# Attention front: another place for the third query transposes, the first exponentials and two weight splits

## What was changed

Only the order of instructions within the attention stage changes, on three engines. On TensorE, the transposes of the first eight query heads of token block 0 (`transpose_qk(2)`) stand after the whole projection of these heads for block 1 rather than inside it; two slices of the next projection then stand between them and the first scores, and the next transposes (`transpose_qk(3)`) move by one slice. On ScalarE, the two halves of the second output weight's high part (`split_out`) move behind `qk_out(2)` and behind `probs_out(0)`, and `exps(0)` stands ahead of `qk_out(3)`. On VectorE, the matching low parts move behind `sink_args(0)` and `mask_max(2)`.

```diff
--- ScalarE
                     qk_out(0)
-                    split_out(o + 1, (o + 1) % 2, (0,))
                     qk_out(1)
                     qk_out(2)
                     act.activation(warm[:, :], minus_half[:, :], ACT.Exp)
-                    split_out(o + 1, (o + 1) % 2, (1,))
+                    split_out(o + 1, (o + 1) % 2, (0,))
+                    exps(0)
                     qk_out(3)
-                    exps(0)
                     exps(1)
                     sink_exps(0)
                     probs_out(0)
+                    split_out(o + 1, (o + 1) % 2, (1,))
                     exps(2)
                     probs_out(1)
--- VectorE
                     split_in(u + 2, (u + 2) % 2, (3,))
-                    split_out(o + 1, (o + 1) % 2, (0,))
                     rope_products(3)
                     mask_max(0)
                     mask_max(1)
                     sink_args(0)
-                    split_out(o + 1, (o + 1) % 2, (1,))
+                    split_out(o + 1, (o + 1) % 2, (0,))
                     rope_products(4)
                     mask_max(2)
+                    split_out(o + 1, (o + 1) % 2, (1,))
                     mask_max(3)
--- TensorE
                     queries(1, 1, range(0, HALF))
                     transpose_qk(1)
-                    queries(1, 1, range(HALF, HALF + 2))
+                    queries(1, 1, range(HALF, KD))
                     transpose_qk(2)
-                    queries(1, 1, range(HALF + 2, KD))
+                    queries(2, 0, range(0, 2))
                     score(0)
                     score(1)
-                    queries(2, 0, range(0, HALF + 1))
+                    queries(2, 0, range(2, HALF))
                     transpose_qk(3)
-                    queries(2, 0, range(HALF + 1, KD))
+                    queries(2, 0, range(HALF, KD))
```

## The program it belongs to

```python
qkv = h @ w_qkv                                  # 16 query heads, 4 key and 4 value heads of 64
q, k = apply_rope(q, cos, sin), apply_rope(k, cos, sin)
s = jnp.einsum('bnqkgd,bnskd->bnkgqs', qb, kw).astype(jnp.float32) * scale
s = jnp.where(mask, s, jnp.finfo(jnp.float32).min)
p = jax.nn.softmax(jnp.concatenate([s, sink], axis=-1), axis=-1)[..., :-1]
o = jnp.einsum('bnkgqs,bnskd->bnqkgd', p, vw).reshape(B, S, N_Q_HEADS * HEAD_DIM)
return o @ w_o                                   # added to the residual x
```

## Baseline

| what | value |
|---|---|
| time, median of 3 runs (lowest to highest) | 924.43 us (924.32 to 925.01) |
| the profiled execution: its time, its span in the trace | 925.67 us, 923.4 us |
| TensorE matmuls busy | 912.8 us, 99% of the span |
| VectorE busy | 742.8 us, 80% |
| ScalarE busy | 444.4 us, 48% |
| GpSimd busy | 27.9 us, 3% |
| the chain of work that ended last, share on TensorE | 96% |

### One profiled run, no edit

How to read it: one execution, slowest core, us unless ns; L and a number is a source line. 1 busy time by engine, 2 the same in 40 slices (tenths; PEclk the granted TensorE clock), 3 DMA queues, 4 the chain that set the end, 5 groups by cost and what they waited for, 6 DMA issues and landing times.

```text
span 923.4 us, 12980 instructions
## 1 busy us (share of the span) xinstructions
PE 912.8 (99%) x4172; PEld 755.2 (82%) x4172; DVE 742.8 (80%) x1319; ACT 444.4 (48%) x621; POOL 27.9 (3%) x53
## 2 busy tenths in 40 slices
PE   8999999999999999999999999999999999999997
PEld 6888888888888888888888888888788888888885
DVE  6988888768987988888889878887866689788884
ACT  6453544455434534435355353444666473544433
POOL 1000000000000000000010000000411000000000
PEclk9999999999999999999999999999999999999999
DMA  8766574446743674655457656475520188565631
GB/s 295 254 196 214 164 223 158 160 146 252 263 163 110 212 230 152 220 188 184 148 169 247 209 171 221 154 221 187 179 94 19 49 283 264 162 217 168 204 115 46
DMA packets 122101, 168.83 MB, mean 183 GB/s; under 512 B 8588, under 2 KB 98772, under 8 KB 122068
## 3 DMA queue, kind: packets, MB, share of 16 engines
q1 hardware_dynamic: 121792, 168.09, 55.6%
q10 hardware_dynamic: 276, 0.30, 0.1%
HBM read 167.31 MB, written 1.05 MB: 182 GB/s over the span
## 4 chain that ended last, share of the span: by engine, by line
PE 96%; DMA 1%; DVE 1%; ACT 1%; issue 0%; POOL 0%; SPq 0%; POOLq 0%; ACTq 0%
PE acc L1219 31%; PE proj L1203 20%; PE proj L1204 20%; PE proj L1205 20%; PE tp L1256 1%; PE proj L1280 1%; DMA raw_in<-in_w_ff_in 1%; DMA raw_in<-in_attn_w_qkv 1%; PE acc L1412 1%; PE acc L1438 1%; PE proj L1412 1%; PE tp L1438 1%; PE tp L1269 1%; DVE in_lo L773 0%; ACT scratch L646 0%
## 5 line engine op out<-in xcount | busy, mean ns | idle before, releaser
L1203 PE MATMUL proj<-in_hi,xT_hi 128*128 128x512 f32 x840 | 329.3, 392 | 0.2 <-issue 0.2
L1205 PE MATMUL proj<-in_hi,xT_lo 128*128 128x512 f32 x840 | 327.0, 389 | 0.0
L1204 PE MATMUL proj<-in_lo,xT_hi 128*128 128x512 f32 x840 | 326.8, 389 | 0.0
L773 DVE TENSOR_TENSOR in_lo<-raw_in,in_hi 128x1024 fp32r<-128x1024 f32 x208 | 246.2, 1224 | 38.1 <-ACT in_hi L460 37.9
L460 ACT ACTIVATE in_hi<-raw_in 128x1024 fp32r<-128x1024 f32 x208 | 209.1, 1051 | 12.6 <-DMA raw_in<-in_w_ff_in 3.9
L845 DVE STREAM_TRANSPOSE scratch<-gated 32x128 f32<-32x128 f32 x640 | 193.4, 302 | 8.3
L1203 PEld LDWEIGHTS proj<-in_hi,xT_hi 128*128 128x128 f32 x840 | 157.7, 188 | 33.4 <-issue 0.8
L1205 PEld LDWEIGHTS proj<-in_hi,xT_lo 128*128 128x128 f32 x840 | 157.7, 188 | 32.9
L1204 PEld LDWEIGHTS proj<-in_lo,xT_hi 128*128 128x128 f32 x840 | 157.7, 188 | 32.5 <-issue 0.2
L509 ACT ACTIVATE hT_hi<-scratch 128x512 fp32r<-128x512 f32 x40 | 25.4, 634 | 258.8 <-DVE scratch L845 258.8
L780 DVE TENSOR_TENSOR out_lo<-raw_out,out_hi 128x1024 fp32r<-128x1024 f32 x96 | 113.2, 1220 | 2.9 <-ACT out_hi L468 2.7
(11 more groups left out here) (126 smaller groups left out, 463.9 us busy)
## 6 DMA issues: line engine op xcount, KB each, us to landing
raw_in<-in_w_ff_in SPq DMA_DIRECT2D x344, 256.0 KB, 6.3
raw_out<-in_w_ff_out SPq DMA_DIRECT2D x88, 512.0 KB, 5.2
raw_in<-in_conv_w_in SPq DMA_DIRECT2D x24, 512.0 KB
raw_in<-in_attn_w_qkv SPq DMA_DIRECT2D x12, 512.0 KB
raw_out<-in_conv_w_out SPq DMA_DIRECT2D x8, 512.0 KB, 5.5
raw_out<-in_attn_w_o SPq DMA_DIRECT2D x8, 512.0 KB, 3.8
scratch<-in_w_ff_in SPq DMA_DIRECT2D x8, 256.0 KB
x<-in_x SPq DMA_DIRECT2D x2, 512.0 KB, 5.4
```

What stands on the lines that cost most here:

```text
L773: dve.tensor_tensor(in_lo[:, slot, 2 * q:2 * q + 2, :], raw[:, 2 * q:2 * q + 2, :], in_hi[:, slot, 2 * q:2 * q + 2, :].bitcast(F32), ALU.s ...
L1203: pe.matmul(proj[t][:, :], x_hi, in_hi[:, slot, k, :], start=(k == 0), stop=False)
L1204: pe.matmul(proj[t][:, :], x_hi, in_lo[:, slot, k, :], start=False, stop=False)
L1205: last = pe.matmul(proj[t][:, :], x_lo, in_hi[:, slot, k, :], start=False, stop=(k == KD - 1))
```

## A guess before measuring

The prediction took TensorE to bound the kernel; pauses of 0.81, 0.31 and 0.32 us, 1.44 together and about 1.5 with restarts, taken from 924.43 us gave 922.9 us, with a range of 922.2 to 923.9.

## On the chip

New time over old: 0.9981, so close to no change.

| | before | after |
|---|---|---|
| time, median of 20 runs | 924.46 us | 923.0 us |
| lowest to highest | 923.54 to 925.3 us | 922.6 to 923.79 us |
| ratio to before, 95% interval | | 0.9981 (0.9975 to 0.9987) |
| the profiled execution: time, span | 925.67 us, 923.4 us | 923.01 us, 920.7 us |
| TensorE matmuls busy | 912.8 us | 912.2 us |

What follows compares the result with a forecast made beforehand.

Steps and rivals of the forecast that it cites:

- only pauses on TensorE count: Whole kernel: TensorE is busy for 99% of the span, so the change gains only what it removes from TensorE's attention-front pauses.
- The sum: Attention front on TensorE: three pauses together cost 1.44 us, with restarts about 1.5 us, and the new order closes all.
- nothing gives the gain back later: After the attention front: weight splits land in idle ScalarE and VectorE time, later steps follow TensorE, so the gain reaches the end.
- The first pause: Ahead of the third transposes, waiting for GpSimd's sums: 0.81 us lost, covered by two more slices, 1.4 us, ahead of them.
- The second pause: Ahead of the first scores: 0.31 us, closed as the query copy loses a 1.06 us weight copy ahead and two slices cover it.
- The third pause: Ahead of the first probability transposes: 0.32 us, closed because the first exponentials no longer wait behind the fourth query copy.

## Afterwards

### Why the prediction was right, and where its account was not

**The cause.** The kernel became faster because TensorE no longer pauses in the attention front. Before, it stood still for 0.81 us ahead of the third transposes (those of the first eight query heads for token block 0, which waited for GpSimd's rotary sums), 0.31 us ahead of the first scores (for ScalarE's copy of the transposed queries) and 0.32 us ahead of the first probability transposes (for ScalarE's exponentials). After, all three are gone, and the stretch that holds them, from the second key transposes to the first probability transposes, went from 12.77 to 11.20 us with the same work in it. TensorE's new order does this by itself: with only TensorE's list changed the stretch was 11.17 us without a pause, and the kernel took 923.13 us, beside 924.7 us for the kernel before; all of the change gave 923.0 us, beside 924.46.

**That only pauses on TensorE count.** Right. Its busy time stayed near 912 us (912.8 and 912.2), and over all the kernels that were timed the median followed the stretch: 11.2 to 11.3 us with 922.9 to 923.3, 12.0 to 12.1 us with 923.6 to 923.9, 12.77 us with 924.46.

**The sum, 1.44 us of pauses and a little for restarts, 1.5 in all.** Right: the stretch lost 1.57 us, of which 1.44 are the pauses, and the medians lost 1.46 us, for 922.9 us predicted and 923.0 measured. After a pause the next small matmuls were slower too: the third transposes took 0.41 us to the next start after their pause and 0.35 without one. The sum needs only that each pause goes, whatever ends it. So the number came out although the prediction named what ends the second pause only in part, and what ends the third wrongly; that another part of the same change ended the third was luck.

**That nothing gives the gain back later.** Right. From the first probability transposes to the end of the span the profiled executions took 244.1 us before and 244.2 us after. The weight splits that moved on VectorE and ScalarE fell into time in which these engines would have waited.

**The first pause: two more slices ahead of the third transposes.** Right, and no other part of the change did it. With ScalarE's and VectorE's edits alone these transposes still waited 0.76 us for GpSimd. The sums came no earlier than before, counted from the second key transposes: they ended 2.37 us after these before and 2.53 us with the whole change. What moved is the turn of the third transposes, due 1.61 us after the key transposes before and 2.99 us with the change; a slice, three projection matmuls, takes 0.69 us.

**The second pause: the query copy loses a weight copy ahead of it, and two slices now cover it.** Half right. Taking the weight copy away is enough in TensorE's old order: with ScalarE's and VectorE's edits alone the scores did not wait. But the two slices are not what the change added. As many stood between the third transposes and the scores before, and they are needed (without them the scores waited 0.93 us, although no weight copy was ahead). What TensorE's new order added for the scores are the two slices ahead of the third transposes: ScalarE's chain from the landing of the last query weights to the end of the query copy took 5.79 us before and with TensorE's list alone changed, while the scores were due 4.30 us after the second key transposes before (0.81 us of it the first pause) and 4.81 us with that list changed. With TensorE's new order and the weight copy in its old place they did not wait in one profile (0.21 us were left) and waited 0.40 us in another, in which the last weights had landed 0.56 us later. So either edit can close this pause, and the two together leave margin: with the whole change the copy ended 0.60 us ahead of the scores, although the weights had landed as late as in the profile that waited. What that margin is worth on average the times don't resolve: 923.13 us without it, 923.0 and 922.94 us with it, in intervals of 0.6 to 0.8 us to either side.

**The third pause: the first exponentials no longer wait behind the fourth query copy.** This step failed as an account of the changed kernel. With the exponentials put back behind that copy the stretch stayed at 11.20 us and the time at 922.94 us. What closes the pause in the new order is that the fourth transposes, those of the same heads for token block 1, stand one slice earlier: from them to the probability transposes TensorE has four slices (3.22 us from 673.29 to 676.51) where it had three. With TensorE's order but these transposes one slice later, ScalarE in its old order, the wait was back with 0.31 us. The exponentials' move is enough in TensorE's old order (with ScalarE's and VectorE's edits alone there was no wait there); in the new one it covers what is covered already.

### What to carry to other kernels

Where one engine is busy all the time but for short waits, list these waits, measure each from where the next instruction could have started, and see for each whether work that is due anyway can stand ahead of it; here their sum, 1.44 us, was a good forecast of the 1.46 us at the medians. When two edits would each close a wait, test each by itself: the sum of the two edits' gains alone (1.60 and 0.76 us in the stretch) is more than the two together (1.57 us), and without that test the credit goes to the wrong one. Look also at what stood in a place before: a cover that is needed need not be one that the change brought. And a wait that was closed with 0.2 us to spare in one profile, behind a transfer, was open again in another, in which that transfer landed 0.6 us later.

### What the runs showed of the hardware

The rotary sums that TensorE waited for were themselves slowed. GpSimd takes two sums per block, alike in shape. On VectorE and GpSimd before:

```profile
666.35 1.23 DVE L773 TENSOR_TENSOR in_lo<-raw_in,in_hi 128x1024 fp32r<-128x1024 f32 x1
```

```profile
666.43 1.74 POOL L417 TENSOR_TENSOR scratch<-gated 128x256 f32<-128x256 f32 x1 [2.36 <-DVE gated L1053]
668.14 0.72 POOL L418 TENSOR_TENSOR scratch<-gated 128x256 f32<-128x256 f32 x1
```

and after:

```profile
665.81 1.43 DVE L773 TENSOR_TENSOR in_lo<-raw_in,in_hi 128x1024 fp32r<-128x1024 f32 x1 [0.47 <-ACT in_hi L460]
```

```profile
665.42 0.73 POOL L417 TENSOR_TENSOR scratch<-gated 128x256 f32<-128x256 f32 x1 [3.50 <-DVE gated L1053]
666.12 1.72 POOL L418 TENSOR_TENSOR scratch<-gated 128x256 f32<-128x256 f32 x1
```

In both traces the sum that begins while VectorE's subtraction is under way takes 1.0 us more than the other, and after the change, where the first sum had begun earlier, the subtraction took 1.43 us instead of 1.23. Had the sums before ended 1.0 us earlier, at about 667.9, TensorE, due at 668.10, would not have waited; that is worked out from the rows, and no run moved the subtraction to try it. With only ScalarE's and VectorE's lists changed, the first sum began at 665.28, 0.03 us ahead of the subtraction: that sum took 0.73 us, the subtraction 1.79 us and the second sum 1.70 us. The Trainium skill's page "SBUF — State Buffer" (section "SBUF: two separate sides") says that VectorE and GpSimd share a pair of ports as an exclusive lock, and that of a VectorE instruction with two inputs in SBUF and a GpSimd instruction that reads SBUF the one that starts first holds it for its whole length while the other blocks. These traces agree in which of the two was held up: the sum, with 1.74 us against 0.72, where the subtraction had begun first, and the subtraction, with 1.43 and 1.79 us against 1.23, where the sum had.

The landing of the last query weights against TensorE's own progress moved by up to 0.9 us between the profiled executions of the different kernels: ScalarE began with them between 0.59 us (the changed kernel) and 1.50 us (the changed kernel with the exponentials put back) before the second key transposes.
